# Six more weight buffers, the second memory keys partly ahead of the output products, and the compression's first layer inside q and u

### What is the reference?

```python
xn = rmsnorm(h, norm_mix)
proj = xn @ w_in                                   # q, three k/v pairs, u and v, gates
k_cmp = compress(kvc[:, :, 0], pe_cmp_k, w_cmp_k1, w_cmp_k2)   # gelu(blocks @ w1) @ w2
v_cmp = compress(kvc[:, :, 1], pe_cmp_v, w_cmp_v1, w_cmp_v2)
o_nsa = nsa_attention(q, k_cmp, v_cmp, ...)
o_sgu = chunked_sgu(u, v, ln_sgu, w_spatial, b_spatial)
mg = sigmoid(xn @ w_merge + b_merge)
mixed = mg[:, :, 0] * (o_nsa @ w_proj_a) + mg[:, :, 1] * (o_sgu @ w_proj_b)
h = h + mixed @ w_out
hq = rmsnorm(h, norm_mem_q) @ w_mq
mkv = rmsnorm(mem, norm_mem_kv) @ w_mkv            # memory keys and values
h = h + softmax(hq @ mk.T * 128 ** -0.5) @ mv @ w_mo
gate, up = split(rmsnorm(h, norm_ffn) @ w_gate_up)
h = h + (silu(gate) * up) @ w_down
return rmsnorm(h, norm_final)
```

### Which lines change?

Three things. Six more weight buffers join the rotation: two (`AFTER_HEADS`) for the two chunks of the memory values' weights, loaded once the attention's heads are done, in room that the late tiles leave after several of them share storage (`hidden` and `g_final` over the memory keys and values, `mix_b` over `ffn_tanh`); four (`LATE`), over the low part of the memory and over the tiles of high parts, for chunks 47 to 50, loaded once the memory values have been computed. The second memory keys' matmuls are cut at other places: half of their first half goes ahead of the output products, the other half and a quarter of the second half stand before h is turned; their weights are split earlier on ScalarE and VectorE. And half of `first_layer` on the first blocks runs after two of the four q and u chunks. Every product is computed as before.

```diff
--- before.py
+++ after.py
@@ -82,7 +82,11 @@
 EARLY = 3
 AFTER_SQUARES = (EARLY + SLOTS, EARLY + SLOTS + 1)
 AFTER_X = (EARLY + SLOTS + 2, EARLY + SLOTS + 3)
-EXTRA = AFTER_SQUARES + AFTER_X
+
+AFTER_HEADS = (C["pb"] + SLOTS + 4, C["pb"] + SLOTS + 5)
+
+LATE = tuple(C["mv"] + 2 + SLOTS + 6 + n for n in range(4))
+EXTRA = AFTER_SQUARES + AFTER_X + AFTER_HEADS + LATE
 
 SLOT, USE, BEFORE, _free = [], [], [], deque((n, 0) for n in range(SLOTS))
 for _i in range(NCHUNK):
@@ -133,6 +137,7 @@
         for n in range(SLOTS):
             slot(o + n * CW)
         o += SLOTS * CW
+        h0 = o
         WH = at("w_hi", o, [P, HSLOTS, CW], F32R); o += HSLOTS * CW
         CST = at("cst", o, [P, NCOL]); o += NCOL
         TOK = at("tok", o, [P, NTOK, T]); o += NTOK * T
@@ -179,6 +184,7 @@
 
         x0 = o
         XH = at("x_hi", o, [P, KT, T], F32R); o += KT * T
+        r0 = o
         XIN = at("x_raw", o, [P, HEAD + KT * T])
         XRAW = XIN[:, HEAD:HEAD + KT * T].rearrange("p (k t) -> p k t", k=KT)
         XL = at("x_lo", o + HEAD, [P, KT, T], F32R)
@@ -207,27 +213,35 @@
         PP = at("probs", o, [P, 3, T]); o += 3 * T
         PT = at("probs_t", o, [P, 4, T]); o += 4 * T
         VZ = at("v_tok", o, [P, 2, T]); o += 2 * T
+        first_slots = []
         for n in range(EARLY):
-            slot(v0 + n * CW)
+            first_slots.append(v0 + n * CW)
         o = max(o, v0 + EARLY * CW)
         assert o <= total, o
 
         o = a0
-        MK = at("mem_keys", o, [P, MH, MEM]); o += MH * MEM
-        MV = at("mem_values", o, [P, MB, MH * P]); o += MB * MH * P
+        MK = at("mem_keys", o, [P, MH, MEM])
+        MV = at("mem_values", o + MH * MEM, [P, MB, MH * P])
+        HID = at("hidden", o, [P, FT, OWN])
+        GF = at("g_final", o + FT * OWN, [P, T])
+        o += MH * MEM + MB * MH * P
+        HG = at("h_final_gain", o, [P, T])
+        ENDROWS = at("end_rows", o, [2, P + T])
         HQ = at("hq", o, [P, MH, OWN]); o += MH * OWN
         XP = at("x_probs", o, [P, 2, MEM]); o += 2 * MEM
         XPT = at("x_probs_t", o, [P, 2, MB, P]); o += 2 * MB * P
         OX = at("ox", o, [P, MH, OWN]); o += MH * OWN
-        GTH = at("ffn_tanh", o, [P, 2, 4 * OWN]); o += 8 * OWN
+        GTH = at("ffn_tanh", o, [P, 2, 4 * OWN])
+        MB2 = at("mix_b", o, [P, KT, OWN]); o += KT * OWN
         HP = at("h_turned", o, [P, KT, OWN]); o += KT * OWN
-        HID = at("hidden", o, [P, FT, OWN]); o += FT * OWN
-        GF = at("g_final", o, [P, T]); o += T
         SQJ = at("h_sq", o, [P, T]); o += T
-        HG = at("h_final_gain", o, [P, T]); o += T
-        ENDROWS = at("end_rows", o - T, [2, P + T])
-        MB2 = at("mix_b", o, [P, KT, OWN]); o += KT * OWN
-        assert o <= total, o
+        slot(o)
+        slot(o + CW)
+        for off in (r0 + HEAD, r0 + HEAD + CW, h0, h0 + CW):
+            slot(off)
+        for off in first_slots:
+            slot(off)
+        assert o + 2 * CW <= total, o
 
         def cc(name, a=0, b=None):
             c, w = COL[name]
@@ -338,6 +352,10 @@
                     sp.wait_ge(xsum_ready, 1)
                 elif i in AFTER_X:
                     sp.wait_ge(chunk_used, C["vals"] + 1)
+                elif i in LATE:
+                    sp.wait_ge(chunk_used, C["mv"] + 2)
+                elif i in AFTER_HEADS:
+                    sp.wait_ge(values_done, 4)
                 elif BEFORE[i]:
                     sp.wait_ge(chunk_used, BEFORE[i])
                 if i < NCHUNK - LAST_FEW:
@@ -560,8 +578,8 @@
             merge_tanh(1)
             act.wait_ge(values_done, 5)
             act.activation(ON[:, :, :].rearrange("p j t -> p (j t)"), OB[:, 0:4 * OWN], ACT.Copy).then_inc(on_ready, 1)
+            high(C["mk1"])
             stage("pa")
-            high(C["mk1"])
             high(C["mv"])
 
             def h_square(n, half):
@@ -811,6 +829,7 @@
             mixa = MIX[:, :, :].rearrange("p k t -> p (k t)")
             mixb = MB2[:, :, :].rearrange("p k t -> p (k t)")
             mixed(mixb, "pb", 1, b_mixed)
+            lower(C["mk1"])
             mixed(mixa, "pa", 0, a_mixed)
             dve.wait_ge(a_mixed, 1)
             for half in range(2):
@@ -841,7 +860,6 @@
                 dve.tensor_tensor(MK[:, 2 * n:2 * n + 2, :], keys_bank(n)[:, :].rearrange("p (h m) -> p h m", h=2),
                                   RSM[:, :].unsqueeze(1).broadcast_to((P, 2, MEM)), ALU.mult).then_inc(mk_ready, 1)
 
-            lower(C["mk1"])
             memory_keys(0)
             lower(C["mv"])
             dve.wait_ge(h_loaded, 16)
@@ -1025,8 +1043,8 @@
             ins.then_inc(gate_done, 1)
 
             dst = new_lin("qu")
-            for m in range(4):
-                halves(C["qu"] + m, dst, XOWN[2 * m:2 * m + 2], m == 0, m == 3)
+            for m in range(2):
+                halves(C["qu"] + m, dst, XOWN[2 * m:2 * m + 2], m == 0, False)
 
             def v_half(half):
                 i = C["v"] + half
@@ -1041,29 +1059,33 @@
             pe.wait_ge(blocks_copied, 1)
             ws = [weights(C["w1"] + s) for s in range(2)]
 
-            def first_layer(half, blocks):
+            def first_layer(half, blocks, us=range(8)):
 
                 x = blocks[:, :, :, :].rearrange("p s g (m r) -> p s (g m) r", r=8)
-                for u in range(8):
+                for u in us:
                     cols = slice((8 * half + u) * P, (8 * half + u + 1) * P)
                     for s in range(2):
                         ins = pe.matmul(hid[s * HD:(s + 1) * HD, 0:P], x[:, s, :, u], ws[s][:, cols],
                                         start=half == 0 and u == 0, stop=half == 1 and u == 7)
                 return ins
 
-            def memory_keys(n, a):
+            first_layer(0, GFST, range(4))
+            for m in range(2, 4):
+                halves(C["qu"] + m, dst, XOWN[2 * m:2 * m + 2], False, m == 3)
+
+            def memory_keys(n, a, ks=range(KT)):
 
                 i = C[f"mk{n}"]
                 wh, wl = high_of(i), low_of(i)
-                for k in range(KT):
+                for k in ks:
                     cols = slice(k * 256 + a * P, k * 256 + (a + 1) * P)
                     for m, (w, x) in enumerate(((wh, MHI), (wh, ML), (wl, MHI))):
                         ins = pe.matmul(keys_bank(n)[:, a * MEM:(a + 1) * MEM], w[:, cols], x[:, k, :],
                                         start=k == 0 and m == 0, stop=k == KT - 1 and m == 2)
-                if a == 1:
+                if a == 1 and ks[-1] == KT - 1:
                     ins.then_inc(chunk_used, 1)
 
-            first_layer(0, GFST)
+            first_layer(0, GFST, range(4, 8))
             turns("qu")
             first_layer(1, GSEC).then_inc(chunk_used, 2)
 
@@ -1195,15 +1217,17 @@
                 ins.then_inc(ss_summed, 1)
 
             dst = new_lin("o")
+            new_lin("mk1")
+            memory_keys(1, 0, range(4))
             for m in range(4):
                 if m % 2 == 0:
                     pe.wait_ge(mix_ready, m // 2 + 1)
                 halves(C["out"] + m, dst, [MIX[:, 2 * m + u, :] for u in range(2)], m == 0, m == 3)
-            new_lin("mk1")
-            memory_keys(1, 0)
+            memory_keys(1, 0, range(4, 8))
+            memory_keys(1, 1, range(2))
             h_turns(0, 0)
             h_turns(0, 1)
-            memory_keys(1, 1)
+            memory_keys(1, 1, range(2, 8))
             h_sums(0)
             dst = new_lin("mq")
             for m in range(2):
```

### What did one profiled run look like?

The page is one execution under the profiler, slowest core; times in us unless marked ns, Lnnn a source line. Parts: engine busy times, 40 slices in busy tenths (PEclk is TensorE's granted clock), DMA queues, the critical chain, the costliest instruction groups (busy, mean ns, idle before and its releaser), DMA issues.

```text
span 241.0 us, 3220 instructions; the slowest of 8 cores (237.2 to 241.0 us)
## 1 busy us (share of the span) xinstructions
PE 231.6 (96%) x1316; PEld 130.7 (54%) x1316; DVE 75.5 (31%) x167; ACT 71.1 (29%) x141; POOL 10.7 (4%) x24
## 2 busy tenths in 40 slices
PE   8999999999999999999799999889999999999992
PEld 8888899937434445655538787633333323522210
DVE  0547906202509766671282412020101101100001
ACT  5779100071605556542511312310110110120002
POOL 2000521000000000000000000000000000000000
PEclk9988889998889999999998988999888888889898
DMA  6999999999999999999999999779999999999971
GB/s 147 309 318 321 330 349 328 334 337 355 321 329 345 332 337 329 340 330 358 334 339 352 334 354 328 238 271 296 306 341 326 341 339 349 344 330 351 281 275 44
DMA packets 12372, 76.06 MB, mean 316 GB/s; under 512 B 1347, under 2 KB 1604, under 8 KB 3910
## 3 DMA queue, kind: packets, MB, share of 16 engines
q1 hardware_dynamic: 12214, 75.73, 94.6%
q10 hardware_dynamic: 144, 0.13, 0.2%
HBM read 75.59 MB, written 0.26 MB: 315 GB/s over the span
## 4 chain that ended last, share of the span: by engine, by line
PE 67%; issue 30%; ACT 0%; POOL 0%; POOLq 0%; DVE 0%; ACTq 0%
PE lin L927 20%; PE lin L1036 4%; PE heads L955 3%; PE lin L1061 3%; PE heads L1220 3%; PE heads L1015 3%; PE score L1061 3%; PE score L1220 3%; PE lin L1015 2%; PE score L1080 2%; PE turn L1088 2%; PE lin L1050 2%; PE heads L1099 2%; PE score L984 2%; PE turn L984 2%
## 5 line engine op out<-in xcount | busy, mean ns | idle before, releaser
L927 PE MATMUL lin<-w_raw,h_turned 128*64 128x512 f32 (+1 forms) x224 | 49.8, 602 | 0.2 <-issue 0.2
L927 PEld LDWEIGHTS lin<-w_raw,h_turned 128*64 128x64 f32 x224 | 17.0, 150 | 27.6 <-issue 25.4
L927 PE MATMUL lin<-w_raw,xc 128*64 128x512 f32 x96 | 23.3, 619 | 0.0
L927 PE MATMUL lin<-w_raw,hidden 128*64 128x512 f32 x72 | 17.7, 638 | 0.2 <-DMA w_raw<-wst 0.2
L875 DVE SCALAR_TENSOR_TENSOR ffn_tanh<-ffn_tanh,turn 128x256 f32<-128x256 f32 (+1 forms) x6 | 2.4, 399 | 43.7 <-ACT ffn_tanh L608 43.7
L444 ACT ACTIVATE tok<-lin,rq 128x512 f32<-128x512 f32 (+1 forms) x7 | 4.4, 626 | 36.3 <-PE lin L927 28.3
L638 DVE TENSOR_TENSOR w_lo<-w_raw,w_hi 128x2048 fp32r<-128x2048 f32 x6 | 13.7, 2284 | 3.5 <-ACT w_hi L454 3.5
L454 ACT ACTIVATE w_hi<-w_raw 128x2048 fp32r<-128x2048 f32 x6 | 11.5, 1910 | 9.2 <-PE lin L1061 5.6
L927 PEld LDWEIGHTS lin<-w_raw,xc 128*64 128x64 f32 x96 | 6.2, 141 | 10.0 <-issue 10.0
L927 PEld LDWEIGHTS lin<-w_raw,hidden 128*64 128x64 f32 x72 | 5.2, 143 | 11.6 <-issue 10.5
L507 ACT ACTIVATE probs_t<-turn 128x512 f32<-128x512 f32 x8 | 4.8, 597 | 16.8 <-PE turn L1088 16.8
(11 more groups left out here) (243 smaller groups left out, 394.6 us busy)
## 6 DMA issues: line engine op xcount, KB each, us to landing
w_raw<-wst SPq DMA_DIRECT2D x65, 1024.0 KB, 18.0
w_raw<-wst SPq DMA_DIRECT2D x4, 512.0 KB, 25.9
w_raw<-w SPq DMA_DIRECT2D x4, 256.0 KB, 6.5
x_raw<-xT SPq DMA_DIRECT2D x2, 512.0 KB, 10.5
mem_raw<-memT SPq DMA_DIRECT2D x1, 1024.0 KB, 12.0
cst<-cst SPq DMA_DIRECT2D x1, 848.0 KB, 16.3
x_raw<-xT SPq DMA_DIRECT2D x3, 256.0 KB, 6.5
x_raw<-x0T SPq DMA_DIRECT2D x1, 264.0 KB, 3.1
```

The source lines that it names most:

```text
L927: ins = pe.matmul(dst[s * OWN:(s + 1) * OWN, 0:width], x, w[:, (2 * u + s) * width:(2 * u + s + 1) * width], start=first and u == 0, stop= ...
```

### What were the times without the change?

| | before |
|---|---|
| median of 3 runs | 244.22 us (243.12 to 245.34) |
| the profiled execution | 242.81 us, span of its slowest core (core 2) 241.0 us |
| spans of cores 0 to 3, 4 to 7 | 239.5 to 241.0 us, 237.2 to 239.5 us |
| granted TensorE clock, cores 0 to 3, 4 to 7 | 0.898 to 0.905, 0.919 to 0.935 |
| TensorE busy | 231.6 us (96%) |
| VectorE, ScalarE, GpSimd busy | 75.5, 71.1, 10.7 us |
| weight and input traffic | 76.06 MB, mean 316 GB/s; the weight queue's packets take 94.6% of 16 engines' span |

### Did it help?

Faster: a run takes 0.9% less time than it did.

| | before | after |
|---|---|---|
| median | 243.40 us (242.83 to 245.34, 11 runs) | 241.31 us (239.77 to 248.71, 11 runs) |
| ratio | | 0.991 (0.9885 to 0.9934) |
| the profiled execution | 242.81 us, span 241.0 us (core 2) | 242.15 us, span 240.3 us (core 3) |
| granted TensorE clock of the eight cores | 0.898 to 0.935 | 0.985 to 0.999 |
| TensorE busy on the slowest core | 231.6 us (96%) | 217.3 us (90%) |

The kernel is 0.9% faster, 2.1 us. The 248.71 us is a run in which two cores were at 0.87 to 0.88; it is left out of the ratio.

What follows compares the result with a forecast made beforehand. TensorE and the DMA engines were taken to bound the kernel together. 1.36 + 0.47 gave 1.8 us, less 0.2 to 0.3 us for the clock; 244.2 less about 1.6 gave 242.6 us, range 240.6 to 244.8.

Steps and rivals of the forecast that it cites:

- The six buffers fill the stream's hole, but only 0.47 us of TensorE's waits hang on it.: Weight stream at 150 to 160 us: about 1.0 MB lacking, stream could end some 3 us sooner, 0.47 us counted.
- Twelve matmuls of the second memory keys cover the 1.36 us gap before the output products.: Ahead of the output products: 1.6 us of moved matmuls cover TensorE's 1.36 us gap, and their splits fit.
- Half the first layer inside q and u removes no wait.: At 48 to 61 us: no wait there to remove; only what TensorE's clock meets changes, with no size given.
- A filled gap lets the clock fall sooner, which costs 0.2 to 0.3 us.: After the filled gap, near 124 us: the clock falls sooner to 0.81 under dense work; 0.2 to 0.3 us lost.
- On the other side: late weights and the split on VectorE hold the output products back, 245.5 us.: Before branch a's mixing: late weights make the keys' 2.28 us VectorE split delay the output products; about 245.5 us.

Runs made afterwards that it cites:

- the next kernel on that chip: The six buffers and new layout alone, with matmuls and splits in the old order, against the kernel before: 246.66 us against 255.37 us, ratio 0.964.

### Why was the prediction near, and for the wrong reason?

242.6 us was forecast from 244.2 and 241.3 us was measured, inside the range. That the number came near is luck: the sum behind it was not what happened.

The main cause first. The 2.1 us of the first comparison are, as far as the runs show, a difference of clock and not a gain that this change brings at any clock. The kernel before was profiled at a granted clock of 0.90 to 0.93 on its eight cores, with TensorE busy for 231.6 us, the changed kernel at 0.985 to 0.999 with 217.3 us; and at 20 to 40 us, where no instruction had been changed yet, all eight cores stood at 0.85 to 0.87 against 1.00. With all cores of both kernels at 0.97 to 1.00 they took 240.51 us each, ratio 1.001 (0.9987 to 1.0037). The changed kernel was at full clock in both comparisons and still took 0.8 us more in the first (241.31 against 240.51). So of the 2.9 us between the kernel before in the first comparison and at full clock (243.40 less 240.51), 0.8 belong to something else, the chip perhaps, and about 2.1 are left for the clock.

What a lower clock costs depends on the buffers. With the slowest cores of both at 0.87 to 0.88 the six buffers alone took 246.66 us against 255.37, ratio 0.964 (0.959 to 0.969). At full clock the stream of weights, some 340 GB/s without a hole, sets the end, and neither more buffers nor another order moved it. The later TensorE is, the more the old set of buffers makes the stream stand still, and the more the new ones save.

- **The six buffers fill the stream's hole, but only 0.47 us of TensorE's waits hang on it.** Half right. They fill it; what it is worth was read from one execution at one clock. At full clock the hole isn't there: the kernel before moved 354 and 334 GB/s at 150 to 160 us. At 0.87 it had three holes, down to 41 GB/s; the buffers closed two of them and took 8.1 us off the spans of such cores. The 0.47 us were the tie between two limits of similar length: TensorE's own work and the stream. Which of them ends last was the question, and the clock answers it.
- **Twelve matmuls of the second memory keys cover the 1.36 us gap before the output products.** The gap closed, but at full clock 1.22 of the 1.36 us came back as waiting for the low part of those keys' weights. The splits' room had been read from a trace at 0.90, where the output products start at 120.14 us. In the kernel before at full clock they start at 113.49 us, 6.7 us earlier, while the keys' weights still land only at 110.1 to 110.7 us, and VectorE's 2.28 us no longer fit behind them. This is the term of the sum that was wrong. With 20 us of TensorE work added the splits did fit, and 1.1 of the 1.36 us arrived on a slow core (core 6).
- **Half the first layer inside q and u removes no wait.** True, and it adds one: 1.10 us for the copied blocks, which ScalarE delivers after the moved matmuls are due. At full clock the cross-attention's values started at 146.58 us with the whole change and at 145.64 us without. That it changes what TensorE's clock meets was also forecast, with no size. With the added work it had one: a clock of 1.00 instead of 0.81 to 0.85 at 55 to 60 us, and a lead of 0.89 us on core 6 in spite of the wait.
- **A filled gap lets the clock fall sooner, which costs 0.2 to 0.3 us.** The direction is right where the clock moves at all; the size differs from core to core. At full clock it stayed at 1.00 behind the closed gap too. With the added work it fell sooner, and the output products behind the gap took 7.95 us instead of 7.11 on core 6, of which part came back later: 1.36 less 1.1 leaves about 0.2 us. On core 0, which does not set the time, TensorE gained only 0.2 us over the same part of the program, so 1.1 of the 1.36 were lost.
- **On the other side: late weights and the split on VectorE hold the output products back, 245.5 us.** The mechanism came in small, the cost did not. At full clock ScalarE waited 4.18 us for those weights, the split followed, and TensorE stood for 1.22 us ahead of the output products, in place of the 1.36 us gap: nothing gained there and nothing lost, and the stream set the end. With the order alone and the old buffers at 0.87 the kernel took 255.82 us against 255.37, within the scatter.

The order is not worthless. With 20 us of extra TensorE work, at a clock of 0.93, the whole change took 253.76 us, the buffers alone 255.61 and the kernel before 259.60: once the buffers keep the stream nearly whole, TensorE sets the end, and there the order counts, partly by its waits and partly by the clock. Each of the two limits has to be looked at in turn.

The Trainium skill, page "Perfetto Trace Analysis", section "Identifying Performance Opportunities", says that gaps repeating on the engine that should be saturated can mean that there is not enough SBUF for the next tile. By that rule the stretches in which the stream fell to 220, 190, 41 and 87 GB/s on a core at 0.81 ask for buffers. The trace agrees for two of the three holes: with six more buffers the first moved 334 GB/s and the last 283. It doesn't for the middle one, which stayed at 193 and 25 GB/s.

What stays open: which part of the 2.1 us the change would keep with both kernels at 0.90 to 0.93. Of the kernel before's eleven runs in the first comparison the clock is known for the profiled execution only, and no run has the whole change without added work at such a clock. It may be little: at 0.93 to 0.955 the kernel before took 241.27 us, 0.8 us above what both take at full clock. Open too is what the whole change does at 0.87. In the 248.71 us run its two slow cores took 246.3 and 246.9 us, where such cores took 242.7 to 245.2 us with the buffers alone; one run is too few to say that the order costs there.

### What carries over to other kernels?

Before a difference is explained, compare the granted clock of the two profiles in a stretch where both kernels run the same instructions; if it differs there, the two traces can't tell the change from the clock, and only executions at a like clock can. In a kernel with two limits of equal length, buffers between them buy tolerance: they bring nothing while the fast side waits, and much once the consumer is late. A slot that is free in a trace at a low clock may be gone at full clock, so a moved dependency is to be checked at both.

### What did the runs show of the hardware?

The granted clock was not one for all cores. In the same execution of the kernel before, cores 0, 1, 4 and 5 had 0.872 to 0.880 and the others 0.994 to 0.999. The slow cores always came in pairs (0 and 1, 4 and 5), and in the profiled run of the next kernel on that chip they were other pairs (2 and 3, 6 and 7); in other runs all of one die or all eight were slow. Another chip kept every pair at 0.97 or more for the same program in 24 of 25 runs, a third had all eight at 0.93 to 0.955. In the dense stretches of a slow core the rows stand at 0.81 of 2.4 GHz, a few at 0.71. The Trainium skill, page "TensorE: Matmul & The Clock Gate", Part 1, tells of a peak-current limit that takes a whole die to 13/16 of the clock, 81.2%, once three of its cores run dense matmuls. The level agrees with the 0.81 of the rows. That the whole die goes agrees with some runs only: in one, cores 0 to 3 stood at 0.874 to 0.881 and cores 4 to 7 at 0.988 to 0.996. In others two of a die's four cores went, and on one chip mostly none under the same load; here the measurement decides.

The order of the work moved the clock as well, at the same place on all eight cores. With work added to both, TensorE was busy without a pause from 50 to 60 us and its clock was down to 0.81 to 0.85 at 55 to 60 us; with half of the compression's first layer moved between the q and u chunks and a wait of 1.10 us there, it stayed at 1.00.

A second surprise was what the low clock costs once the stream starves too. In the profiled executions, with the old buffers the cores at 0.87 took 14.7 us more than those at 1.00 (medians 251.6 and 236.9), with the new ones 6.6 us (243.5 and 236.9).
